# Gather of expert rows from the residual's two parts, interleaved with the first gate; a different order of row casts and results in the expert loop

## What was changed

- The rows that are gathered are no longer the normed rows. ACT and DVE split the residual itself into `rh` and `rl`, a quarter at a time, during the output projection. The gain of the norm is applied while PSUM is evicted to `xall` (`g2x`), and the reciprocal root of each token is fetched per seat (`rscale`, one more tiny product) and applied in the SiLU and in the product of gate and up.
- The routing picks from the logits; its softmax values are used only for the combination weights, which are now computed after the loop. Ranks use fp32r products; row numbers are prepared earlier on GpSimd.
- The gather runs by quarters: blocks 0 and 1, then gate unit 0, block 2, gate unit 1, block 3, gate units 2 and 3. Evictions, casts of the first expert's rows and casts of the weights are ordered to match, and a fifth PSUM bank takes part.
- In the loop the cast of the next expert's rows waits for the end of the up units only and no longer for the split part of the down product. DVE fetches seats and picks behind the second gate unit and not behind the first down unit.
- The sum of an expert's result waits for each PSUM bank by itself. Behind the loop the last two split units are cast ahead of the results, and half of the loads of the scattered rows go out from ACT's queue.

```diff
             sp.wait_ge(scattered, 16 * E * n_rounds)
-            rows = scratch[:, :].rearrange("(k t p) d -> p t k d", k=2, p=P)
             for t in range(TT):
                 for s in range(2):
                     cols = slice(s * D // 2, (s + 1) * D // 2)
-                    for k in range(2):
-                        sp.dma_start(yk[:, t, k, cols], rows[:, t, k, cols]).then_inc(yk_in[2 * t + s], 16)
+                    sp.dma_start(yk[:, t, 0, cols], token_rows[:, t, 0, cols]).then_inc(yk_in[2 * t + s], 16)
...
+            def rows_hi(n):
+                act.wait_ge(resid_ready, n + 1)
+                for t in range(TT):
+                    act.copy(rh[:, t, 512 * n:512 * (n + 1)], resid[:, t, 512 * n:512 * (n + 1)]).then_inc(rh_ready, 1)
+
             def squares(n):
-                act.wait_ge(resid_ready, n + 1)
-                for t in range(TT):
-                    ins = act.activation(u2[:, t, 512 * n:512 * (n + 1)], resid[:, t, 512 * n:512 * (n + 1)],
-                                         ACT.Square, accum_out=sq2[:, t, n:n + 1])
-                ins.then_inc(quarters_sq, 1)
-
-            def resid_t(n):
-                for i in (2 * n, 2 * n + 1):
-                    act.wait_ge(u2_t, i + 1)
-                    act.copy(u2t[:, 2 * i:2 * i + 2, :].rearrange("p k l -> p (k l)"),
-                             bank[4 + i % 2][:, :]).then_inc(u2t_a, 1)
+                if n:
+                    act.wait_ge(quarters_sq, TT * n)
+                for t in range(TT):
+                    act.activation(sq_out[:, t, :], resid[:, t, 512 * n:512 * (n + 1)],
+                                   ACT.Square, accum_out=sq2[:, t, n:n + 1]).then_inc(quarters_sq, 1)
+
+            def resid_t(i):
+
+                act.wait_ge(u2_t, i + 1)
+                if i >= 4:
+                    act.wait_ge(logit_parts, i // 2 - 1)
+                k = 2 * i % (KD // 2)
+                act.copy(u2t[:, k:k + 2, :].rearrange("p k l -> p (k l)"), bank[4 + i % 2][:, :]).then_inc(u2t_a, 1)
 
             for c in range(U_OUT + 4, U_EXP):
                 hi_unit(act, c)
                 if (c - U_OUT) % 4 == 2 and c - U_OUT > 4:
+                    rows_hi((c - U_OUT) // 4 - 1)
                     squares((c - U_OUT) // 4 - 1)
                 if (c - U_OUT) % 4 == 0 and c - U_OUT >= 8:
-                    resid_t((c - U_OUT) // 4 - 2)
-            resid_t(D // 512 - 2)
+                    resid_t((c - U_OUT) // 2 - 4)
+                    resid_t((c - U_OUT) // 2 - 3)
+            resid_t(4)
+            resid_t(5)
+            hi_unit(act, U_EXP)
...
-            for n in range(D // 512):
-                act.wait_ge(u2_ready, TT * (n + 1))
-                for t in range(TT):
-                    act.copy(u2h[:, t, 512 * n:512 * (n + 1)], u2[:, t, 512 * n:512 * (n + 1)]).then_inc(u2h_ready, 1)
-
-            for k in range(0, KD, 2):
+                own(act.activation(rt["ge"][:, t, :], rt["gp"][:, t, :], ACT.Exp, bias=esum[:, t:t + 1],
+                                   accum_out=esum[:, 2 + t:3 + t]))
+            act.wait_ge(route_d, 3)
+            for t in range(TT):
+                own(act.activation(rt["pe"][:, t, :], rt["sel8"][:, t, :], ACT.Exp, bias=esum[:, 4 + t:5 + t],
+                                   accum_out=esum[:, 6 + t:7 + t]))
+                own(act.activation(rt["pt"][:, t, :], rt["top"][:, t, 0:2], ACT.Exp, bias=esum[:, 4 + t:5 + t]))
+            act.sem_inc(route_a, 1)
+
+            def gathered_out(k):
                 act.wait_ge(xall_mm, k + 1)
-                ins = act.copy(xall[:, k, 0:2 * SEQ], bank[2 + k % 4][:, :])
-                ins.then_inc(xall_a, 1)
+                act.activation(xall[:, k, 0:2 * SEQ], gather_bank(k)[:, :], ACT.Copy,
+                               scale=g2x[:, k:k + 1]).then_inc(xall_a, 1)
...
                 act.wait_ge(gate_ready, n + 1)
-                act.activation(gate_sb[:, :], gate_sb[:, :], ACT.Silu).then_inc(silu_e, 1)
+                act.wait_ge(rscale_ready, n + r + 1)
+                act.activation(gate_sb[:, :], gate_sb[:, :], ACT.Silu, scale=rscale[:, 0:1]).then_inc(silu_e, 1)
...
+            def first_rows_hi(q, r):
+                ks = slice(4 * q, 4 * q + 4)
+                (expert_rows_hi(SLOTS * r, ks)).then_inc(xs0_hi, 1)
+
+            for q in range(4):
+                gathered_out(4 * q)
+                gathered_out(4 * q + 2)
+                act.wait_ge(xall_d, 2 * q + 2)
+                act.wait_ge(xall_a, 2 * q + 2)
+                first_rows_hi(q, 0)
+                if q in (1, 2):
+                    hi_of(act, first_unit(1 + q, 0))
             act.wait_ge(routed, 1)
             n_rounds = act.value_load(nrounds[0:1, 0:1], min_val=1, max_val=SEQ // SLOTS)
...
-                    act.wait_ge(halves_used, step_unit(0, n).h)
+                    act.wait_ge(halves_used, step_unit(0, n).h - (2 * SPLIT_DOWN if later else 0))
                     expert_rows_hi(at, slice(0, KD)).then_inc(xs_hi, 1)
                     up_lo(n - 1)
...
+                for q in range(SPLIT_DOWN):
+                    hi_of(act, last_unit(q, r))
                 result_lo(n - 2)
                 hidden_out(n - 1)
-                for q in range(SPLIT_DOWN):
-                    hi_of(act, last_unit(q, r))
                 result_lo(n - 1)
                 act.wait_ge(y_ready, 4 * n)
...
+            act.wait_ge(scattered, 16 * E * n_rounds)
+            for t in range(TT):
+                for s in range(2):
+                    cols = slice(s * D // 2, (s + 1) * D // 2)
+                    act.dma_start(yk[:, t, 1, cols], token_rows[:, t, 1, cols]).then_inc(yk_in[2 * t + s], 16)
...
+            def rows_lo(n):
+                for t in range(TT):
+                    dve.wait_ge(rh_ready, TT * n + t + 1)
+                    dve.tensor_tensor(rl[:, t, 512 * n:512 * (n + 1)], resid[:, t, 512 * n:512 * (n + 1)],
+                                      rh[:, t, 512 * n:512 * (n + 1)].bitcast(F32), ALU.subtract).then_inc(rl_ready, 1)
...
-            def normed(n):
-                s = slice(512 * n, 512 * (n + 1))
-                for t in range(TT):
-                    dve.scalar_tensor_tensor(out=u2[:, t, s], in0=resid[:, t, s], scalar=stat2[:, t:t + 1],
-                                             in1=g2b[:, s], op0=ALU.mult, op1=ALU.mult).then_inc(u2_ready, 1)
-
-            def normed_lo(n):
-                s = slice(512 * n, 512 * (n + 1))
-                dve.wait_ge(u2h_ready, TT * (n + 1))
-                dve.wait_ge(u2_ready, TT * (n + 1))
-                for t in range(TT):
-                    dve.tensor_tensor(u2l[:, t, s], u2[:, t, s], u2h[:, t, s].bitcast(F32),
-                                      ALU.subtract).then_inc(u2l_ready, 1)
...
-            normed(0)
-            dve.wait_ge(route_a, 2)
-            own(dve.reciprocal(esum[:, 10:12], esum[:, 2:4]))
-            own(dve.reciprocal(esum[:, 12:14], esum[:, 6:8]))
-            own(dve.tensor_tensor(rt["pe"][:, :, :], rt["pe"][:, :, :],
-                                  esum[:, 12:14][:, :, None].broadcast_to([P, TT, 8]), ALU.mult))
-            for t in range(TT):
-                own(dve.max(rt["top"][:, t, :], rt["pe"][:, t, :]))
-                own(dve.max_index(tix[:, t, :], rt["top"][:, t, :], rt["pe"][:, t, :]))
...
-            dve.tensor_tensor(rt["mm"][:, :, :], rt["m0"][:, :, :], rt["m1"][:, :, :], ALU.add).then_inc(route_d, 1)
-            for n in range(1, D // 512):
-                normed(n)
+            dve.tensor_tensor(mm[:, :, :], rt["m0"][:, :, :], rt["m1"][:, :, :], ALU.add).then_inc(route_d, 1)
+            dve.tensor_scalar(esum[:, 0:TT], rt["gm"][:, :, 0], -1.0, None, ALU.mult).then_inc(route_d, 1)
+            dve.tensor_scalar(esum[:, 4:6], rt["top"][:, :, 0], -1.0, None, ALU.mult).then_inc(route_d, 1)
+            for t in range(TT):
+                ins = dve.tensor_scalar(rt["t32"][:, t, :], rt["m1"][:, t, :], rowbase[:, t, 1:2], None, ALU.mult)
+                if t == 0:
+                    beside(ins)
+            own(ins)
+            for t in range(TT):
+                ins = dve.scalar_tensor_tensor(out=rowid[:, t, 0:E], in0=rt["m0"][:, t, :], scalar=rowbase[:, t, 0:1],
+                                               in1=rt["t32"][:, t, :], op0=ALU.mult, op1=ALU.add)
+                if t == 0:
+                    beside(ins)
+            own(ins)
             dve.wait_ge(ranks, 1)
...
                 dve.wait_ge(silu_e, n + 1)
                 dve.wait_ge(up_ready, n + 1)
-                dve.tensor_tensor(up_sb[:, :], gate_sb[:, :], up_sb[:, :], ALU.mult).then_inc(h_ready, 1)
+                dve.wait_ge(rscale_ready, n + r + 1)
+                dve.scalar_tensor_tensor(out=up_sb[:, :], in0=up_sb[:, :], scalar=rscale[:, 0:1], in1=gate_sb[:, :],
+                                         op0=ALU.mult, op1=ALU.mult).then_inc(h_ready, 1)
...
-                dve.wait_ge(native_used, 2 * n + 2)
```

(208 more changed lines are left out.)

131 lines of the change are left out of this document (61 added, 70 removed).

## The program it belongs to

```python
proj = u @ w_in                                  # u = rmsnorm([meta; x]); GLA and FoX heads follow
h = h + mix @ w_out[l]                           # 256 tokens x 2048
u2 = _rmsnorm(h, norm2_g[l])
h = h + hier_moe(u2, ...)                        # below
out = _rmsnorm(h, norm_f_g)[:, N_META:]

def hier_moe(u, w_rg, b_rg, w_re, b_re, w_g, w_u, w_d):   # 4 groups x 8 experts
    p_group = softmax(xt @ w_rg + b_rg);  g_idx = argmax(p_group)
    e_logits = (xt @ w_re[g_idx]) + b_re[g_idx]
    top_v, top_i = lax.top_k(softmax(e_logits), 2)
    top_v = top_v / sum(top_v)                   # combine = p_group[g_idx] * top_v
    for each of 32 experts e:                    # D = 2048, D_EXPERT = 512
        y += (silu(xt @ w_g[e]) * (xt @ w_u[e]) * combine[:, e]) @ w_d[e]
```

## Where the time went without the edit

| what | before |
|---|---|
| median of 3 runs | 1586.85 us (1586.18 to 1588.02) |
| the profiled execution's own time | 1588.13 us |
| its span in the trace | 1586.4 us |
| granted TensorE clock, mean | 0.975 |
| PE busy | 1455.1 us (92%) |
| DVE busy | 1222.8 us (77%) |
| ACT busy | 1024.4 us (65%) |
| DMA moved | 487.88 MB, mean 308 GB/s |
| chain that ended last | PE 69%, DVE 17%, issue 11% |

### One profiled run, no edit

The page is one execution under the profiler, slowest core; times in us unless marked ns, Lnnn a source line. Parts: engine busy times, 40 slices in busy tenths (PEclk is TensorE's granted clock), DMA queues, the critical chain, the costliest instruction groups (busy, mean ns, idle before and its releaser), DMA issues.

```text
span 1586.4 us, 22785 instructions
## 1 busy us (share of the span) xinstructions
PE 1455.1 (92%) x6798; PEld 1007.0 (63%) x6798; DVE 1222.8 (77%) x1542; ACT 1024.4 (65%) x1336; POOL 305.7 (19%) x106
## 2 busy tenths in 40 slices
PE   6999999999995889999999999999999999999981
PEld 4999999989884655555555555555555555555550
DVE  4664455655546689989998999899989998998974
ACT  4554434435444577878787878778777878787852
POOL 3000000000000003222422232223223322323230
PEclk9999999999996999999999999999999999999996
DMA  9854555636651389999999999999999999999964
GB/s 214 217 150 129 133 139 155 160 107 213 211 184 55 146 341 404 406 406 395 406 403 412 399 409 406 407 397 401 409 412 402 400 413 408 400 404 408 393 287 160
DMA packets 172797, 487.88 MB, mean 308 GB/s; under 512 B 14080, under 2 KB 112432, under 8 KB 122304
## 3 DMA queue, kind: packets, MB, share of 16 engines
q1 hardware_dynamic: 169120, 478.52, 79.9%
q0 software_dynamic: 3632, 8.76, 1.9%
HBM read 480.94 MB, written 18.87 MB: 315 GB/s over the span
## 4 chain that ended last, share of the span: by engine, by line
PE 69%; DVE 17%; issue 11%; DMA 1%; DVEq 1%; ACT 0%; SPq 0%; ACTq 0%; POOLq 0%
PE bank L1835 14%; DVE lo L415 11%; PE bank L1814 10%; PE bank L1815 8%; PE bank L1550 6%; PE bank L1552 6%; PE bank L1551 6%; DVE yrow L1417 3%; PE bank L1825 3%; PE bank L1853 2%; PE bank L1826 2%; PE bank L1760 2%; PE bank L1758 2%; PE bank L1759 2%; PE bank L1803 1%
## 5 line engine op out<-in xcount | busy, mean ns | idle before, releaser
L415 DVE TENSOR_TENSOR lo<-raw,hi 128x1024 fp32r<-128x1024 f32 x636 | 733.4, 1206 | 3.8 <-ACT hi L409 3.3
L409 ACT CAST hi<-raw 128x1024 fp32r<-128x1024 f32 x636 | 631.5, 1047 | 92.0 <-PE bank L1815 86.0
L1814 PE MATMUL bank<-hi,xs 128*128 128x512 f32 x1024 | 437.5, 427 | 48.7 <-DVE lo L415 45.3
L1815 PE MATMUL bank<-lo,xs 128*128 128x512 f32 x1024 | 406.9, 397 | 0.0
L1814 PEld LDWEIGHTS bank<-hi,xs 128*128 128x128 f32 x1024 | 193.4, 189 | 188.4 <-DVE lo L415 147.7
L374 DVE TENSOR_TENSOR lo<-raw,hi 128x1024 fp32r<-128x1024 f32 x134 | 163.2, 1224 | 191.1 <-ACT hi L366 190.7
L644 POOL DMA_INDIRECT expert_rows<-yrow,idx x32 | 206.4, 6449 | 523.5 <-DVE yrow L1417 507.6
L366 ACT CAST hi<-raw 128x1024 fp32r<-128x1024 f32 x134 | 139.5, 1048 | 182.7 <-PE bank L1552 140.9
L1550 PE MATMUL bank<-uh,hi 128*128 128x272 f32 (+1 forms) x784 | 227.6, 290 | 2.9 <-DVE lo L374 2.9
L1835 PE MATMUL bank<-raw,hf 128*64 128x512 f32 x512 | 226.6, 595 | 0.0
L1551 PE MATMUL bank<-ul,hi 128*128 128x272 f32 (+1 forms) x784 | 224.4, 286 | 0.0
(11 more groups left out here) (304 smaller groups left out, 1243.2 us busy)
## 6 DMA issues: line engine op xcount, KB each, us to landing
raw<-in_w_exp_gate_dram SPq DMA_DIRECT2D x128, 1024.0 KB, 7.9
raw<-in_w_exp_up_dram SPq DMA_DIRECT2D x128, 1024.0 KB, 6.8
raw<-in_w_exp_down_dram SPq DMA_DIRECT2D x128, 1024.0 KB, 7.9
raw<-in_w_in_dram SPq DMA_DIRECT2D x48, 1024.0 KB, 6.0
raw<-in_w_out_dram SPq DMA_DIRECT2D x16, 1024.0 KB, 5.0
yk<-expert_rows SPq DMA_DIRECT2D x8, 512.0 KB, 8.0
resid<-in_x_dram SPq DMA_DIRECT2D x1, 2048.0 KB, 9.1
resid<-in_x_dram POOLq DMA_DIRECT2D x1, 2048.0 KB, 10.7
```

The lines of the kernel that those rows point to most:

```text
L409: act.copy(hi[(u.h0 + s) % SPLIT][:, :], raw[u.slot][:, s * HALF:(s + 1) * HALF]).then_inc(hi_ready, 1)
L415: dve.tensor_tensor(lo[(u.h0 + s) % SPLIT][:, :], raw[u.slot][:, s * HALF:(s + 1) * HALF], hi[(u.h0 + s) % SPLIT][:, :].bitcast(F32), ALU. ...
L1814: pe.matmul(bank[b][:, :], x, part(hi[g], i % 2, 512), start=(q == 0 and i == 0), stop=False)
L1815: ins = pe.matmul(bank[b][:, :], x, part(lo[g], i % 2, 512), start=False, stop=(q == 3 and i == 3))
```

## Timing with the edit

Faster: a run takes 3.4% less time than it did.

The kernel after takes 1532.96 us (median of 4 runs, 1531.76 to 1533.92) against 1586.51 us for the kernel before in the same comparison. The ratio is 0.9661 with a 95% interval of 0.9644 to 0.9678: 53.5 us or 3.4% faster. The profiled execution took 1531.76 us by its own time, with a span of 1530.0 us.

The account below looks back on a forecast made before the run. It took a serial chain before the first gate unit and a loop with PE, DVE and DMA nearly full as bounds; 15 us first stretch, 15 us loop and about 3 us tail sum to 33 us: 1554 us, range 1520 to 1576 us.

Parts of the forecast that it names:

- all three terms of the sum: Whole kernel: 15 us from the first stretch, 15 us from the expert loop, about 3 us from the tail; 33 us together.
- The size in the loop: Expert loop: DVE's removed wait turns mostly into one for weights, gaining 0.5 us per expert, 15 us in all.
- The first stretch: Serial chain from output projection to first gate unit: 13 us from shortening it plus some 2 from picking, 15 us.
- Picking without the softmax: Routing ahead of the loop: picking without the softmax should give some 2 us more.
- Norming and low parts out of the chain: Ahead of the gather: norming (3.4 us) and low parts (4.3 us) leave, as the residual is split during the output projection.
- The weight cast no longer in the way and the gate units between the gather's blocks: Gather: the 2.3 us weight cast no longer holds PE; gate units fill the 3.4 us before the first gate matmul.
- The tail: Behind the loop: bank-wise sums, casts ahead of results and two queues give about 3 us.
- The way to a slower end: Loop: DVE work delays low parts, 0.5 us per expert, 16 us; with gate interleave failing, 1595 us; chance of slower 0.04.

## Afterwards

### Why the prediction was right in direction, and too small

The main cause of the result is one changed wait in the expert loop. ACT had cast the next expert's rows only when the split part of the down product was through, and DVE sat idle 2.6 us per expert until it had. With the wait ended at the last up unit, and nothing else changed, the kernel took 1554.9 us against 1586.7 us, 31.8 of the 53.5 us. The rest lies ahead of the loop (19.75 us to the first expert's native down product, 0.4 of it in the kernel with that wait alone as well) and behind it (4.6 us). These are read from the two profiled executions, which differ by 56.4 us; but for the interleave of gather and gate units, no run isolates a part of the 19.75 or of the 4.6 us.

The forecast was a gain of 33 us, and 53.5 us were measured. That lies in the stated range, which reached down to 1520 us, but all three terms of the sum were too small.

**The direction and the place were right.** The prediction said that the idle time of DVE would go, that the DMA would fill up, and that most of the removed wait would turn into one for weights. It did: ACT waits 3.7 us per expert for weights of a gate unit, and did not before.

**The size in the loop was wrong: 0.5 us per expert foretold, 1.07 us measured.** This is the term that failed most. The prediction read the DMA share of 0.99 at 401 GB/s as nearly full and allowed the period to shrink by 1.6%. It shrank by 3.4%, from 31.45 to 30.38 us, with 420 GB/s at a share of 1.01. The share did not tell the headroom. With 1 MB of the 12 MB of loads per expert left out, the kernel before stayed at 1587.1 us, and the share at 0.97: the loads had not set the period at all. The same omission in the kernel after brought 1508.2 us and a period of 29.60 us, so there this 1 MB costs about 0.8 us per expert. The Trainium skill, Perfetto Trace Analysis, section Roofline, has a lone core bounded by its 16 DMA engines at about 435 GB/s. The trace's 420 GB/s lies below this, and the period of 29 us, for which the prediction wanted 435 GB/s, was not reached.

**The first stretch: 15 us foretold, 19.4 us measured up to the first expert's hidden rows, and the parts were of other sizes.**
- Picking without the softmax: 2 us foretold. The rank products start at 494.56 and not 499.37 us, 4.8 us earlier. Of this, 2.1 us were there already when the last logits came (490.26 and not 492.35 us), and 1.3 us were the norming of the first quarter, which stood in that chain too.
- Norming and low parts out of the chain: 7.7 us foretold. From the rank products to the gather's first product it took 12.1 us before (499.37 to 511.45 us) and 4.5 us after (494.56 to 499.01 us): 7.6 us saved. The sum is near, in part by luck. The norming was 3.4 us of it, but of the eight low parts only two, 1.2 us, stood ahead of the gather's first product at 511.45 us; the others ran beside the products, until 514.9 us. The count of rounds, the picks and a wait of 1.0 us on DVE stood between the one-hot rows and the low parts (2.2 us in all), and made up for most of the difference.
- The weight cast no longer in the way and the gate units between the gather's blocks: 5.7 us foretold. From the gather's first product to the end of the four gate units it took 33.5 us before and 24.2 us after: 9.3 us saved. PE's waits of 2.0 us in the gather and of 3.4 us behind it are both gone. But the interleave is not what filled the second. With the gather in one piece ahead of all gate units this wait was gone too, and the stretch took 26.1 us, 7.4 us less than before: the first expert's rows are now cast a quarter at a time, while the gather runs. And the weight cast still stands between the evictions (2.35 us of DVE at 505.99 us); it only no longer holds PE.
- Behind the gate units 2.3 us were lost again, where the prediction had nothing: from seat product to hidden rows it took 23.6 us before and 25.9 us after. In the kernel after PE waits 1.53 us for a low part of an up unit, and its products then run 0.43 and not 0.23 us apart for 3.4 us. With the gather in one piece neither happens, the 1.8 us that the interleave gives up to there are made up, and the kernel took 1531.7 us, the same. So the interleave gave nothing in the end.

**The tail: 3 us foretold, 4.6 us measured** from the last native product inside the loop to the end.

**The way to a slower end was named, and its mechanism was only in part right.** The prediction feared that seats and picks fetched earlier would stand in front of the low parts that PE waits for, at 0.5 us per expert, and gave 1595 us for it (its own terms add up to some 1591 to 1594 us). They do stand there, but their cost came through the clock. With the late row cast put back the kernel took 1623.8 us, slower than before, as PE's idle time before the third gate unit grew from 1.09 to 1.80 us and the granted clock in the loop fell to 0.91 to 0.94. With seats and picks moved behind the fourth unit it took 1573.5 us at a clock of 1.00. Where the clock did not fall, the period was 31.8 us in both. In the kernel after, with the earlier row cast, PE's longest such wait between 600 and 1450 us is 0.8 us, at a granted clock of 1.00.

### What to carry to other kernels

A DMA share of 0.99 does not show that the loads set the time. Look for an engine that waits for a load; if none does, there is headroom, and leaving a part of the loads out is a cheap test of it. Here 8% fewer bytes left the time of the kernel before as it was, and the share at 0.97. A wait that recurs in each turn of a loop is worth more than a rebuilt stage ahead of the loop: here one line gave 32 us. And a lead that an interleave gives on PE lasts only if the casts for what comes next are ready as well: here 1.8 us of it were gone a few units later, in a wait and in a lower clock behind it.

### What the runs showed of the hardware that was not expected

- Two kernels of this loop that differ by the place of 0.5 us of DVE work had TensorE idle for 1.35 and for 1.80 us ahead of the third gate unit. The first kept a granted clock of 1.00 throughout. In the second it fell to half behind 24 of the 30 idle times and stayed at 1.00 behind the other six; behind a fall, matmuls of 512 columns were 0.43 and not 0.23 us apart for some 3 to 10 us. The price was 50 us, 1623.8 against 1573.5 us. The mean granted clock in the loop was 0.91 to 0.94. The Trainium skill, TensorE: Matmul & The Clock Gate, section A second HAM failure mode: psum-queue depth-cycling, describes a kernel whose clock goes back and forth because of small idle times between groups of matmuls; this trace agrees, with one idle time of 1.80 us per expert.
- The DMA share hardly moves where the rate does: 0.99 at 404 GB/s before and 1.01 at 420 GB/s after. With the native down units loaded by half, in rows of 4 KB and not 8 KB, it is 0.97 at 372 GB/s in the kernel before and 0.99 at 397 GB/s in the kernel after. That the shorter rows are the reason for the last two is only argued.
